# Reordering the work of a hybrid mLSTM / HGRN2 layer inside its time slots

## The chip, the cores and the metric

The kernel runs on the 8 cores of one Trainium2 chip. Each core takes one of the 8 prompts and 16 of the 128 sampled sequences, with all weights of its own; the cores exchange nothing. The metric is the device time of one execution in microseconds, taken on the slowest core.

## The reference, cut to what matters

One layer of a decoder: a norm, one large input projection, two recurrent mixers side by side (each evaluated in chunks), and an output projection with a residual and a last norm.

```python
proj = rmsnorm(x, g_norm) @ w_in                 # 1024 -> 7 x 1024
xm, zm, om, fh, qh, ih, zh = split(proj)
# mLSTM, 4 heads, state C (128 x 256) and n (128)
xc = silu(causal_conv(xm));  q, k = xc @ w_q, xc @ w_k;  v = xm @ w_v
ig, lf = gates([q, k, v] @ w_gate)
hm = layernorm(mlstm_scan(q, k, v, ig, lf, C0, n0, m0)) * sigmoid(om)
hm = (hm + m_skip * xc) * silu(zm)
# HGRN2, 8 heads, state S (128 x 128)
logf = log(lb + (1 - lb) * sigmoid(fh));  kh = (1 - lb) * sigmoid(-fh)
oh = rmsnorm(hgrn2_scan(silu(qh), kh, ih, logf, S0)) * silu(zh)
y = rmsnorm(x + concat([hm, oh]) @ w_out)
```

A prompt has 2048 tokens; a sampled sequence has 8 and starts from a given state.

## The kernel before

**Passes and stages.** A core works through its 17 tiles of 128 tokens in two passes: p = 0 has tiles 0 to 7 of the prompt, p = 1 has tiles 8 to 15 and, as tile 8 of the pass, the 128 tokens of the 16 sampled sequences. `units(p)` groups the tokens for the projections: two units of 512 in the first pass, three of 384 in the second. Each pass has three stages: HGRN (`hgrn(p)`, 8 heads), mLSTM (`mlstm(p)`, 4 heads), and the output (`out_proj(p)`). Each of the five engines has a hand-written program of its own, and semaphores tie them together. At the end of a stage SyncE and POOL wait until all have ended it (`stage_end`), so a load that stands behind `stage_end` on SyncE's queue waits for the last engine.

**Slots of HGRN.** A head has 8 slots, one for each tile of the prompt. In a slot TensorE (PE in the profile) does the scores of a tile, then the *fillers* that the table `FILL[p][s]` names for the slot, then the tile's output and state update (`output`). A filler is a projection of a unit of tokens: f, q and z belong to the next HGRN head, x is the input of the mLSTM, c is its convolution. VectorE (DVE) does in each slot `update`, then `mask`, then what `between0` or `between1` gives: `sums` (a scan of the log forget gates), `centre` (subtracts the sums at mid-tile), `kmod` and `qmod` (the decayed keys and queries, which the scores of the next head need), `xm` (copies x out of its bank), `squares`, `mix`. ScalarE (ACT) does `forget`, `logf`, `exps` (needs `centre`), `query` and `zgate` (both copy a projection out of its bank with a SiLU), `key_halves`, `kmt`, `conv_silu`, `out_copy`, `post`. GpSimd (POOL) does `decays`, `qmodf`, `squares`, `normed` and issues the weight loads (`load_w`).

**Banks.** The projections of HGRN take their PSUM banks in turn from a ring of four, `ringD` (banks 0, 1, 2 and 6). TensorE, which works in order, waits until the reader of the fourth take before has emptied the bank. In the second pass the takes of a head are, in order: two updates of the sampled state, f0, f1; f2, two more updates; x0, x1; x2, q0; q1, q2; one score matrix of the sampled tokens, c0, z0; c1, z1; z2, c2.

**Slots of the mLSTM.** A pass has 32 slots A (4 heads h of 8 tiles i) and a few more to finish. TensorE does in a slot: `m_scores`, `tok` (v and k of the next head's tile), at some slots `qk`, the z and o projections that `zo_groups(p, A)` gives, at some `m_tr`, in the second pass the sampled state (`s_inter` and others), and `m_out`. VectorE: `s_update`, `m_update`, `m_mask`, `stats`, `tok`, `qk`, then `divisors` and `gating`. What follows a unit's last tile is spread over later slots by `post_steps`, d slots later: `divisors` (d = 1, VectorE, five tiny instructions), `roots` and `hidden` (2, POOL), `skips` (3, POOL) and `m_tr` (3, TensorE), `gating` (4, VectorE: `t1` with the o gate, then two `t2` with the skip), `m_mix` (5, POOL, with the z gate). z and o are kept for three units in the first pass and for four in the second, so ScalarE takes z out of its bank only after `m_mix` of the unit three (four) before, and o after that unit's `t1`. In the second pass `s_decay(gi)` on POOL scales four sampled states of 128 x 256 in one instruction, every second slot, and `s_sums(h)` on VectorE takes 16 columns out of a bank.

**Loads on POOL's queue.** Weights of two blocks, 512 KB, are loaded ahead by `load_w`; `m_loads(p, A)` gives the slot, one behind the last use of the blocks that they replace. `load_out(p, hf)` loads half of `w_out`, in two transfers of 1024 KB each. In the first pass both halves are issued ahead of slot 0. The output stage of the first pass begins with `y_first(0)` and `y_first(1)` in slot 32; a tile's half of y is 16 matmuls, 8 over the HGRN half (`y_part(p, i, hf, 0)`) and 8 over the mLSTM half (`y_part(p, i, hf, 1)`, which needs `m_mix` of the tile's unit). Behind tiles 0 to 5, TensorE's next work is `norm(1, 0)`, the transposes of the first x tile of the second pass, and SyncE loads that tile only behind `stage_end`.

## Time and profile before

| | |
|---|---|
| runs | 1026.53 us median of 3 (1024.46 to 1029.27) |
| the profiled execution | 1028.02 us, span of its slowest core (core 3) 1026.5 us |
| spans of the 8 cores | 1010.0 to 1026.5 us, granted TensorE clock 0.939 to 0.947 |
| busy share of the span | PE 84%, DVE 63%, ACT 50%, POOL 42% |

The rest of the time of an execution, 1.5 us, lies around the span. TensorE's clock has two levels, 1.2 and 2.4 GHz; "PEclk" is the share of full speed that was granted. "idle before" is how long the engine stood still just ahead of an instruction, and "<-" names what ended the wait. All rows below are of core 3.

### The profile page before, as it was taken

To read this page: it belongs to the slowest core of one execution; us is meant where nothing else is said; L and a number is where in the kernel's file an instruction comes from. 1 tells how busy PE (TensorE), PEld (TensorE's weight loads), DVE (VectorE), ACT (ScalarE), POOL (GpSimd) and SP (SyncE) were. 2 spreads that over 40 slices of the span, in tenths; PEclk is the share of its full clock that TensorE was granted. 3 is DMA by queue.
4 is the path that set the end of the run, shared out by engine and by line. 5 is a ranking of instruction groups with operands and counts; after the bars stand their busy time and mean duration, and the time that the engine had idled before them with its cause. 6 is when DMAs were issued, how large, how long until landed. Compare 5 with 4: busy or idle time off the path is not lost.

```text
span 1026.5 us, 21899 instructions; the slowest of 8 cores (1010.0 to 1026.5 us)
## 1 busy us (share of the span) xinstructions
PE 860.8 (84%) x5358; PEld 478.1 (47%) x5358; DVE 650.0 (63%) x1422; ACT 510.4 (50%) x982; POOL 430.9 (42%) x568
## 2 busy tenths in 40 slices
PE   3789999998879787899999988898865868786896
PEld 2346544444444443344456665656443534443343
DVE  4325577667356577467337888878555687778435
ACT  3444455565355454164556676666444545343042
POOL 5032354444213455321206666656433365565500
PEclk9899899999889898899999999999896999898899
DMA  9364123222119523364162454555415646242844
GB/s 223 48 150 79 22 46 57 44 43 42 22 16 163 90 43 63 137 237 182 28 124 57 116 126 109 125 125 127 107 53 125 160 132 145 74 124 83 196 138 164
DMA packets 78802, 106.32 MB, mean 104 GB/s; under 512 B 4731, under 2 KB 63739, under 8 KB 78558
## 3 DMA queue, kind: packets, MB, share of 16 engines
q0 software_dynamic: 16960, 39.85, 24.8%
q1 hardware_dynamic: 61726, 65.08, 19.8%
q8 instruction: 53, 0.87, 0.3%
q14 instruction: 63, 0.52, 0.2%
HBM read 117.78 MB, written 26.98 MB: 141 GB/s over the span
## 4 chain that ended last, share of the span: by engine, by line
PE 55%; DVE 16%; issue 12%; DMA 6%; ACT 6%; POOL 3%; DVEq 1%; POOLq 0%; ACTq 0%; SPq 0%
PE bank L677 23%; PE bank L662 10%; PE bank L723 4%; DMA s_wr<-w_seq 3%; PE bank L709 3%; PE bank L774 2%; DMA s_xtH<-x 2%; DVE s_t1t L1501 1%; PE bank L473 1%; DVE s_KM L1647 1%; DVE s_AC L1621 1%; ACT s_A L1089 1%; DVE s_t1t L1506 1%; DVE s_st L1465 1%; DVE s_Et L1629 1%
## 5 line engine op out<-in xcount | busy, mean ns | idle before, releaser
L677 PE MATMUL bank<-s_xnT,s_wr 128*128 128x384 bf16 (+1 forms) x1920 | 402.7, 359 | 45.0 <-DVE s_XA L1606 11.4
L677 PEld LDWEIGHTS bank<-s_xnT,s_wr 128*128 128x128 bf16 x1920 | 182.0, 100 | 204.3 <-issue 76.2
L1676 DVE SCALAR_TENSOR_TENSOR s_SG<-s_SG,s_Rt,bank 128x128 f32<-128x128 f32 x128 | 43.8, 342 | 95.2 <-PE bank L755 81.0
L1971 POOL TENSOR_TENSOR s_SQ<-s_Oh 128x384 bf16<-128x384 f32 (+1 forms) x40 | 39.5, 987 | 103.2 <-ACT s_Oh L1154 71.8
L1952 POOL TENSOR_TENSOR s_QMf<-s_A,s_Rt 128x256 f32<-128x256 f32 x64 | 39.4, 646 | 94.8 <-ACT s_Rt L1102 79.8
L1914 POOL DMA_DIRECT2D s_wr<-w_seq x60 | 35.6, 594 | 73.8 <-PE bank L677 53.7
L1621 DVE TENSOR_TENSOR_SCAN s_AC<-s_msk,s_A 128x384 f32<-128x384 bf16 (+1 forms) x40 | 45.1, 1147 | 31.2 <-ACT s_A L1089 31.2
L994 ACT ACTIVATE s_Cd<-s_CF,s_DECb 128x257 bf16<-128x257 f32 x60 | 30.8, 513 | 60.3 <-DVE s_CF L1449 59.4
L2094 POOL TENSOR_TENSOR s_XA<-s_t1t,s_zb 128x768 bf16<-128x768 f32 (+1 forms) x20 | 37.1, 1854 | 53.2 <-DVE s_t1t L1506 43.0
L723 PE MATMUL bank<-s_wr,s_xnT 128*128 128x512 bf16 x272 | 59.0, 379 | 0.0
L1283 ACT ACTIVATE s_junk<-s_Y 128x512 bf16<-128x512 f32 x34 | 21.4, 630 | 73.8 <-POOLq L315 43.1
L1982 POOL TENSOR_TENSOR s_On<-s_Oh,s_ssh 128x384 bf16<-128x384 f32 (+1 forms) x40 | 45.1, 1131 | 28.7 <-ACT s_ssh L1167 25.5
L1647 DVE SCALAR_TENSOR_TENSOR s_KM<-s_A,s_AC 128x384 bf16<-128x384 f32 (+1 forms) x40 | 41.4, 1062 | 21.9 <-ACT s_AC L1109 21.9
L774 PE MATMUL bank<-s_SG,s_QMf 128*128 128x128 f32 x240 | 54.2, 308 | 0.6
L1990 POOL TENSOR_TENSOR s_Sst<-s_Sst,s_P 128x256 f32<-128x256 f32 x64 | 49.9, 808 | 8.1 <-DVE s_Sst L1718 8.0
L1667 DVE TENSOR_TENSOR s_ATsb<-bank,s_cmask 128x128 bf16<-128x128 f32 x128 | 36.2, 283 | 23.4 <-PE bank L755 22.9
L1449 DVE SCALAR_TENSOR_TENSOR s_CF<-s_CF,s_DECb,bank 128x257 f32<-128x257 f32 x64 | 30.8, 481 | 27.5 <-PE bank L537 26.3
L774 PEld LDWEIGHTS bank<-s_SG,s_QMf 128*128 128x128 f32 x240 | 36.9, 194 | 11.4 <-issue 1.5
L1962 POOL TENSOR_TENSOR s_QMf<-s_QS,s_QMf 128x512 f32<-128x512 bf16 (+2 forms) x40 | 41.5, 1055 | 0.6
L723 PEld LDWEIGHTS bank<-s_wr,s_xnT 128*128 128x128 bf16 x272 | 26.6, 98 | 32.0
L709 PE MATMUL bank<-s_XA,s_dg 128*128 128x512 bf16 (+2 forms) x160 | 35.3, 343 | 7.3 <-ACT s_QS L1071 6.8
L1862 DVE TENSOR_TENSOR s_Y<-bank,s_Y 128x512 f32<-128x512 f32 x34 | 23.1, 688 | 27.1 <-PE bank L662 14.7
(273 smaller groups left out, 1923.6 us busy)
## 6 DMA issues: line engine op xcount, KB each, us to landing
s_wr<-w_seq POOLq DMA_DIRECT2D x60, 512.0 KB, 6.3
s_Y<-x SPq DMA_DIRECT2D x17, 512.0 KB, 6.1
y<-s_Y SPq DMA_DIRECT2D x17, 512.0 KB, 2.7
s_Sst<-sS SPq DMA_DIRECT2D x16, 512.0 KB, 5.3
sSo<-s_Sst SPq DMA_DIRECT2D x16, 512.0 KB, 5.1
s_Cst<-sC SPq DMA_DIRECT2D x16, 512.0 KB, 4.5
sCo<-s_Cst SPq DMA_DIRECT2D x16, 512.0 KB, 3.2
s_xtO<-x SPq DMA_DIRECT2D x9, 512.0 KB, 4.9
```

What stands on the lines that cost most here:

```text
L662: m = e.matmul(banks[b][:, :], lhsT=src_[:, kc % 8, i * 128:(i + 1) * 128], rhs=wo[:, (kc + 8) % 16, :], start=kc == 0, stop=kc == 15)
L677: m = e.matmul(banks[b][:, 0:n], lhsT=wr[:, slot, k, :], rhs=xnT[:, k, c0:c0 + n], start=k == 0, stop=k == 7)
L709: m = e.matmul(banks[b][:, 0:n], lhsT=dg[kc % 2][:, j, :], rhs=XA[:, kc, c0 + j + 1:c0 + j + 1 + n], start=j == 0, stop=j == 3)
L723: m = e.matmul(banks[b][:, :], lhsT=xnT[:, k, i * 128:(i + 1) * 128], rhs=wr[:, s0_:s0_ + 4, k, :], start=k == 0, stop=k == 7)
L774: m = e.matmul(banks[bo][:, oc], lhsT=QMf[h % 2][:, cs], rhs=SG[:, h, :], start=False, stop=True)
L1621: e.tensor_tensor_scan(out=AC[:, c0:c0 + n], data0=msk64[:, c0:c0 + n], data1=A3[:, c0:c0 + n], initial=0.0, op0=ALU.mult, op1=ALU.add).th ...
L1647: e.scalar_tensor_tensor(out=KM[h % 2][:, c0:c0 + n], in0=A1[:, c0:c0 + n], scalar=1.0, in1=AC[:, c0:c0 + n], op0=ALU.add, op1=ALU.mult).t ...
L1676: e.scalar_tensor_tensor(out=SG[:, h, :], in0=SG[:, h, :], scalar=Rt[h % 2][:, i:i + 1], in1=banks[ringU.of("u", p, h, i)][:, 0:128], op0= ...
L1962: e.tensor_tensor(out=QMf[h % 2][:, c0:c0 + n], in0=QS[:, c0:c0 + n], in1=QMf[h % 2][:, c0:c0 + n], op=ALU.mult).then_inc(*g_chain.up(p, h ...
L1971: e.tensor_tensor(out=SQ[:, 0:t1 - t0, :], in0=Oh[:, o:o + t1 - t0, :], in1=Oh[:, o:o + t1 - t0, :], op=ALU.mult).then_inc(*g_post.up(p, h ...
L1982: e.tensor_tensor(out=On[u % 2][:, 0:t1 - t0, :], in0=Oh[:, o:o + t1 - t0, :], in1=ssh[:, h % 2, t0:t1].unsqueeze(2).to_broadcast([128, t1 ...
L1990: m = e.tensor_tensor(out=Sst[hf][:, b0:b0 + 2, :], in0=Sst[hf][:, b0:b0 + 2, :], in1=P16[h % 2][:, 8 * hf + b0:8 * hf + b0 + 2].unsqueeze ...
```

## The change

It moves work between slots and splits a few instructions. No arithmetic is added or removed, except that some instructions become two or four over the same data.

1. HGRN, second pass: the fillers are dealt out anew; x2 has a slot of its own, and slot 7 gets three. `xm` of x0 goes ahead of `centre` on VectorE; on ScalarE `exps` goes behind `kmt` of the third unit, and `conv_silu` and the third `query` go to slot 5.
2. HGRN, first pass: `centre` and `exps` one slot later, `kmod` from slot 5 to 6, both `qmod` in slot 7, `xm` in two slots, `key_halves` in slot 7; on POOL the second `normed` ahead of `decays`.
3. mLSTM: o ahead of z in `zo_groups`; the `t2` half of `gating` becomes `gating2`, one slot later (d = 5); `divisors` ahead of both; `s_sums` at the end of slot 1 of a head in place of the start of slot 2; `s_q` ahead of `divisors`; on ScalarE the copy of v ahead of the state.
4. mLSTM, POOL: `roots` and `hidden` ahead of `s_decay` and `m_mix`; `s_decay` in four instructions in place of one, `m_mix` in two; in the first pass `load_out(0, 1)` in slot 13 in place of ahead of slot 0. The loads of `m_loads` move with z: in the first pass from slots 1, 3, 9, 10, 12, 17, 19, 25, 26, 28 to 3, 4, 9, 11, 12, 19, 20, 25, 27, 28, in the second from 4, 5, 9, 12, 14 to 5, 6, 9, 13, 14.
5. End of the mLSTM, first pass: the HGRN half of y of tiles 0 to 3 in slots 28 to 31, of tiles 4 and 5 in slot 32; the mLSTM half of tiles 0 and 1 in slot 33, of 2 and 3 in slot 34.

```diff
-                [["f0", "f1"], ["f2"], ["x0", "x1"], ["x2", "q0"], ["q1", "q2"], ["c0", "z0"], ["c1", "z1"], ["z2", "c2"]]]
+                [["f0", "f1"], ["f2"], ["x0", "x1"], ["x2"], ["q0", "q1"], ["c0", "q2"], ["c1", "z0"], ["z1", "z2", "c2"]]]
-            every = [(k, c, w) for k in range(1, 4 * nu) for c in range(2) for w in "zo"]
+            every = [(k, c, w) for k in range(1, 4 * nu) for w in "oz" for c in range(2)]
...
+                    if p == 0 and 28 <= A < 32:
+                        y_open(p, A - 28)
+                    elif p == 0 and A == 32:
+                        y_open(p, 4)
+                        y_open(p, 5)
+                    elif p == 0 and A == 33:
+                        y_part(p, 0, 0, 1)
+                        y_part(p, 1, 0, 1)
...
+                    if p == 0 and A == 34:
+                        y_part(p, 2, 0, 1)
+                        y_part(p, 3, 0, 1)
...
-                for part in range(2):
-                    for i in range(4 if p == 0 else 3, 6):
+                for part in range(1 - p, 2):
+                    for i in range(4 - p, 6):
                         y_part(p, i, 0, part)
...
+                    if A > 0 and h2 < 3:
+                        tok(p, h2 + 1, i2)
                     if A < 32:
                         m_state(p, h, i)
-                    if A > 0 and h2 < 3:
-                        tok(p, h2 + 1, i2)
...
                         elif s == 4:
                             if p == 1:
                                 kmt(p, h, 2)
-                                if nx:
-                                    for u in range(nu):
-                                        query(p, h + 1, u)
-                            else:
+                            if nx:
+                                exps(p, h + 1)
+                            if p == 0:
                                 out_copy(p, h, 0)
+                            elif nx:
+                                query(p, h + 1, 0)
+                                query(p, h + 1, 1)
                         elif s == 5:
-                            if nx and p == 0:
-                                query(p, h + 1, 0)
+                            if p == 1:
+                                conv_silu(p, h, 0)
+                            if nx:
+                                query(p, h + 1, 2 * p)
...
-                            conv_silu(p, h, p)
+                            if nx and p == 0:
+                                key_halves(p, h + 1, 0)
+                            if p == 0:
+                                conv_silu(p, h, 0)
...
-                        if i2 == 1:
-                            s_sums(h2)
...
                     if p == 1 and A < 32 and i == 0:
                         s_q(h)
-                        s_mask(h)
+                    for want, step in ((1, divisors), (5, gating2), (4, gating)):
+                        for hh, u, d in post_steps(p, A):
+                            if d == want:
+                                step(p, hh, u)
+                    if p == 1 and A < 32:
+                        if i == 0:
+                            s_mask(h)
+                        elif i == 1:
+                            s_sums(h)
...
                 elif s == 3 and h < 7:
                     sums(0, h + 1, 1)
-                    centre(0, h + 1)
                 elif s == 4:
+                    if h < 7:
+                        centre(0, h + 1)
                     xm(0, h, 0)
...
+                elif s == 6:
+                    if h > 0:
+                        mix(0, h - 1, 1)
                     if h < 7:
                         kmod(0, h + 1, 0)
                         kmod(0, h + 1, 1)
...
+                elif s == 7:
                     squares(0, h, 0)
                     if h < 7:
                         qmod(0, h + 1, 0)
-                elif s == 7 and h < 7:
-                    qmod(0, h + 1, 1)
+                        qmod(0, h + 1, 1)
...
                         sums(1, h + 1, 2)
+                    xm(1, h, 0)
+                    if h < 7:
                         centre(1, h + 1)
-                    xm(1, h, 0)
...
                         if s == 4:
+                            if h > 0 and p == 0:
+                                normed(p, h - 1, 1)
                             if nx:
                                 decays(p, h + 1)
-                            if h > 0:
+                            if h > 0 and p == 1:
                                 normed(p, h - 1, 1)
...
+                for c in range(2):
+                    m = e.tensor_tensor(out=XA[:, 2 * h + c, c0:c0 + n], in0=tv[:, c, :], in1=zv[:, c, :], op=ALU.mult)
...
+                for b_ in range(4):
+                    m = e.tensor_tensor(out=Cst[gi % 3][:, b_, :], in0=Cst[gi % 3][:, b_, :],
+                                        in1=DECb[:, h, 8 + 4 * g + b_:9 + 4 * g + b_].to_broadcast([128, 256]), op=ALU.mult)
...
-                if p == 0:
-                    load_out(0, 1)
...
+                    if p == 0 and A == 13:
+                        load_out(0, 1)
...
+                    for hh, u, d in steps:
+                        if d == 2:
+                            roots(p, hh, u)
+                            hidden(p, hh, u)
                     if p == 1 and i % 2 == 0 and A < 30:
                         s_decay(A // 2 + 1)
```

## Rows read from the trace of the kernel before

**Rows 1.** Windows: start:end, us; busy us of PE, PEld, DVE, ACT, POOL; granted clock

```profile
174.79:198.64 23.85, 21.72 (x135) 11.38 (x135) 17.28 (x34) 14.21 (x23) 11.58 (x13) 1.00 0.27 45
579.37:607.11 27.74, 24.93 (x203) 16.67 (x202) 22.73 (x54) 18.39 (x36) 17.80 (x23) 1.00 0.52 118
...
401.20:439.70 38.50, 29.03 (x128) 12.18 (x129) 20.32 (x44) 9.11 (x21) 16.71 (x20) 0.82 0.46 143
...
785.40:953.30 167.90, 125.42 (x824) 70.12 (x825) 130.10 (x312) 76.61 (x169) 94.51 (x112) 0.93 0.49 123
```

**Rows 2.** Waits of PE in HGRN, first pass, 78:246: us, times, longest

```profile
PE bank L740 <- POOL s_On L1982: 6.8, 6, 1.2
```

**Rows 3.** Timeline (start, us) of POOL and DVE, one head there

```profile
196.33 1.49 POOL L1982 TENSOR_TENSOR s_On<-s_Oh,s_ssh 128x512 bf16<-128x512 f32 x1
...
175.98 2.29 POOL L1962 TENSOR_TENSOR s_QMf<-s_QS,s_QMf 128x512 f32<-128x512 bf16 x2
...
176.75 2.07 DVE L1658 TENSOR_TENSOR s_QM<-s_QS,s_A 128x512 bf16<-128x512 bf16 x1
...
179.21 0.68 DVE L1658 TENSOR_TENSOR s_QM<-s_QS,s_A 128x512 bf16<-128x512 bf16 x1
```

**Rows 4.** Timeline of PE and ACT, one head of HGRN, second pass

```profile
593.15 2.76 PE L677 MATMUL bank<-s_xnT,s_wr 128*128 128x384 bf16 x16 [1.71 <-DVE s_XA L1606]
...
597.85 0.81 PE L709 MATMUL bank<-s_XA,s_dg 128*128 128x384 bf16 x4 [1.08 <-ACT s_QS L1071]
...
603.30 2.03 ACT L1180 ACTIVATE s_Sb<-s_Sst 128x1024 bf16<-128x1024 f32 x2
```

**Rows 5.** Timeline of PE, mLSTM, first pass

```profile
336.02 0.59 PE L515 MATMUL bank<-s_wr,s_XA 128*128 128x256 bf16 x2 [3.50 <-DMA s_wr<-w_seq]
...
336.62 3.27 PE L677 MATMUL bank<-s_xnT,s_wr 128*128 128x512 bf16 x8
...
349.65 3.55 PE L677 MATMUL bank<-s_xnT,s_wr 128*128 128x512 bf16 x8 [2.82 <-ACT s_v L968]
...
378.05 1.89 PE L677 MATMUL bank<-s_xnT,s_wr 128*128 128x512 bf16 x8 [2.50 <-ACT s_v L968]
```

**Rows 6.** Timeline of ACT and DVE at the second of these waits

```profile
348.73 0.51 ACT L994 ACTIVATE s_Cd<-s_CF,s_DECb 128x257 bf16<-128x257 f32 x1 [2.48 <-DVE s_CF L1449]
...
346.77 1.42 DVE L1506 SCALAR_TENSOR_TENSOR s_t1t<-s_t1t,s_mlnh,s_xst 128x512 f32<-128x512 f32 x2 [0.17 <-DVE s_t1t L1501]
```

**Rows 7.** Timeline of POOL, same stage, and landing times of its loads

```profile
308.58 0.56 POOL L1914 DMA_DIRECT2D s_wr<-w_seq  x1 [3.06 <-PE bank L515]
...
DMA to landing us min/median/max: 5.1/5.8/27.1
```

**Rows 8.** Timeline of PE and POOL, end of the mLSTM, first pass

```profile
439.71 0.61 PE L445 MATMUL bank<-s_identb,s_xsbO 128*128 128x128 bf16 x8 [0.85 <-DVE s_xsbO L1338]
...
427.74 2.13 POOL L2094 TENSOR_TENSOR s_XA<-s_t1t,s_zb 128x1024 bf16<-128x1024 f32 x1 [3.43 <-DVE s_t1t L1506]
```

**Rows 9.** Waits of PE, mLSTM, second pass, 785.4:953.3: us, times, longest

```profile
PE bank L545 <- DVE s_sTsb L1438: 10.9, 5, 4.9
PE bank L582 <- DVE s_sTs L1514: 10.2, 4, 4.5
PE bank L677 <- DVE s_snout L1547: 5.1, 3, 1.9
PE bank L677 <- DVE s_Cst L1539: 5.1, 3, 3.1
PE bank L677 <- ACT s_v L968: 4.7, 6, 1.1
```

**Rows 10.** Timeline of DVE, POOL and PE, mLSTM, second pass

```profile
872.66 1.79 DVE L1481 SCALAR_TENSOR_TENSOR s_w<-s_numh,s_tokS 128x3 f32<-128x3 f32 x1
...
872.54 1.89 POOL L2104 TENSOR_TENSOR s_Cst<-s_Cst,s_DECb 128x1024 f32<-128x1024 f32 x1
...
848.95 0.16 DVE L1481 SCALAR_TENSOR_TENSOR s_w<-s_numh,s_tokS 128x3 f32<-128x3 f32 x1
```

More of the change, by code:

```diff
@@ L672, in y_first @@
                 y_part(p, i, 0, 0)
+            def y_first(p, i):
+                y_open(p, i)
                 y_part(p, i, 0, 1)
@@ L867, in out_proj @@
             def out_proj(p):
-                done = 2 if p == 0 else 3
-                for i in range(done, 4 if p == 0 else 3):
-                    y_part(p, i, 0, 0)
-                    y_part(p, i, 0, 1)
-                for part in range(2):
-                    for i in range(4 if p == 0 else 3, 6):
+                for part in range(1 - p, 2):
+                    for i in range(4 - p, 6):
                         y_part(p, i, 0, part)
@@ L1233, in hgrn @@
                                 out_copy(p, h, 0)
-                            if nx:
-                                exps(p, h + 1)
                         elif s == 4:
@@ L1249, in hgrn @@
                                 query(p, h + 1, 1)
-                            if nx:
+                            if nx and p == 1:
                                 key_halves(p, h + 1, 0)
                             if p == 1:
-                                conv_silu(p, h, 0)
+                                conv_silu(p, h, 1)
                             if nx:
@@ L1502, in gating, with gating2 @@
                                        op0=ALU.add, op1=ALU.mult).then_inc(*v_out.up(p, h, u, "t1"))
+            def gating2(p, h, u):
+                _, n, _, _ = units(p)[u]
+                t1v = t1t[:].rearrange("p c n -> p (c n)")[:, 0:2 * n]
+                xv = xst[:].rearrange("p c n -> p (c n)")[:, 0:2 * n]
                 e.wait_ge(*v_out.at(p, h, u, "t1"))
@@ L1584, in mlstm @@
                         tok(p, h + 1, 8)
-                    for hh, u, d in post_steps(p, A):
-                        if d == 1:
-                            divisors(p, hh, u)
-                        elif d == 4:
-                            gating(p, hh, u)
                     if p == 1 and A < 32 and i == 0:
                         s_q(h)
-                        s_mask(h)
+                    for want, step in ((1, divisors), (5, gating2), (4, gating)):
[7 more added lines that the diff above has]
+                            s_sums(h)
             def diag(p, kc):
@@ L1743, in between0 @@
                         kmod(0, h + 1, 1)
-                elif s == 6:
-                    if h > 0:
-                        mix(0, h - 1, 1)
+                elif s == 7:
                     squares(0, h, 0)
@@ L2093, in m_mix @@
                 e.wait_ge(*a_zo.at(p, k, 1, "z"))
[L2094 to L2095 removed]
+                tv = t1t[:].rearrange("p c n -> p (c n)")[:, 0:2 * n].rearrange("p (c n) -> p c n", c=2)
+                zv = zb[:, sl].rearrange("p (c n) -> p c n", c=2)
+                for c in range(2):
+                    m = e.tensor_tensor(out=XA[:, 2 * h + c, c0:c0 + n], in0=tv[:, c, :], in1=zv[:, c, :], op=ALU.mult)
+                m.then_inc(*g_out.up(p, h, "mix", u))
             def s_decay(gi):
@@ L2139, in mlstm @@
                     for hh, u, d in steps:
-                        if d == 2:
-                            roots(p, hh, u)
-                            hidden(p, hh, u)
-                        elif d == 3:
+                        if d == 3:
                             skips(p, hh, u)
```

22 lines of the change are left out of this document (7 added, 15 removed).

## The prediction

> **What bounds the kernel now.** I read the page first: PE is busy for 84% of the span and the chain that ended last runs mostly through PE, so what counts is where PE stands still and why. Then I read the windows by stage, the waits of PE in each stage, and the timelines around the longest ones. The reader should see three things.
>
> A head of HGRN takes 23.85 us in the first pass with PE busy for 21.72, and 27.74 us with 24.93 in the second [rows 1]: 2.1 and 2.8 us of idle per head, and the pattern repeats from head to head. The mLSTM of the second pass is the loose stage: 167.90 us, PE busy 125.42, DVE busy 130.10, clock 0.93. No engine fills it; each slot waits for DVE or ACT in turn. The third thing is contention. A `divisors` instruction on 128x3 numbers takes 0.16 us when POOL is quiet and 1.79 us when a POOL instruction of 1.89 us began just ahead of it; the two end together [rows 10]. The same shows in HGRN: `qmod` of 128x512 takes 0.68 us alone and 2.07 us over POOL's `qmodf` [rows 3]. So a long POOL instruction holds back a short DVE one, and everything behind it in DVE's order.
>
> **HGRN, first pass.** In slot 5 PE waits for the second `normed`, 6.8 us in 6 heads, 1.1 us each [rows 2], because on POOL that instruction (1.49 us [rows 3]) stands behind `decays`, which waits for `exps`. Ahead of `decays` it runs in POOL's idle time and the wait goes. Of the 2.13 us of idle per head the rest, 1.0, is mostly at slots 3 to 5, where `mask` and the bank copies queue behind the chain of `centre`; one slot later `centre` comes behind `mask` and this too should mostly go. What is new: `kmod` and both `qmod` now end just ahead of the next head's scores, which need them. Per head I take 1.1 + 0.6 gained and 0.4 given back there: 1.3, over 7 heads 9 us. Bounds: nothing removed but the wait for `normed`, and one `qmod` held at its full 2.07 - 0.68 = 1.4 us in each head, cancels it (-7 + 10 = +3 us); all idle gone is 7 x 2.1 = -15.
>
> **HGRN, second pass.** PE waits twice per head [rows 4]: 1.71 us for the copy of x0, whose bank q1 takes, and 1.08 us for the first `query`, whose bank c0 takes. `xm` ahead of `centre` frees the first bank in time. But the second wait is the end of a chain (f2, forget, log, three scans, centre, exps, query) that starts in slot 1 and is not made shorter: `xm` ahead of `centre` adds about what `kmt` ahead of `exps` takes away. So PE reaches the wait earlier and waits longer, until the same moment. In the new order of takes q2 gets the bank of q0, and c0 now goes before it. What stands behind the moment of release was c0, z0, c1, z1, z2, c2; it becomes q2, c1, z0, z1, z2, c2: one projection (2.76/2 = 1.38 us) more and one convolution (0.81) less, +0.57 us. In slot 7 ACT's `zgate` of z1 now waits for a matmul of that slot, and the two copies of the sampled states (2.03 us [rows 4]), for which `hs_out` waits, are queued behind it: up to 0.4 us more, 0.1 to 0.2 taken. I take +0.7 per head, +5 us over 7 heads. Bounds: if the release comes earlier than I think, both waits go, 7 x -2.8 = -20; if z1 delays `hs_out` in full, +7.
>
> **mLSTM, first pass.** In slot 9 PE waits 3.50 us for weights [rows 5]. Their load was issued at 308.58 and landed 27.1 us later, against a median of 5.8 for its kind [rows 7], because four transfers of 1024 KB from `load_out` stand ahead of it on the same queue. Two of them move to slot 13, where no load is due for six slots. The first load is issued two slots later, some 7 us by the 28.4 us between the last two rows of [rows 5], which are 8 slots apart; with half the traffic ahead it lands after some 14 us, near 330, ahead of 336. After the wait 8 matmuls take 3.27 us in place of 1.89 [rows 5]: the clock had fallen. Gain 3.5 + 1.4 = 4.9. The two waits of 2.82 and 2.50 us for `s_v` [rows 5] come from ACT's order: the copy of v stands behind the state, the state waits 2.48 us for DVE's `m_update`, and that stands behind `gating` (1.42 us for its `t2` half alone) [rows 6]. With v first the bank is free in time, and with `gating2` a slot later `m_update` is not late. Gain 2.8 + 1.7 (the 3.55 against 1.89 behind the wait) + 2.5 = 7.0. o ahead of z matters only because z waits for `m_mix`, which would have shown once the weights are in time: cover, no term. The sum is 11.9; I take 11.5. Bounds: 4 (the weights or the two waits alone) and 13.
>
> **Its end.** Four HGRN halves of y, up to 4 x 1.89 = 7.6 us of PE work by the like of [rows 5], go into slots 28 to 31. PE's idle in that stretch is 38.50 - 29.03 = 9.5 us [rows 1]. But PE is not what ends the stretch: it stands at 439.71 waiting for the first x tile of the second pass, and that load waits for the end of the stage, which is the last `m_mix` at 427.74 + 2.13 = 429.9 [rows 8]. PE reaches the same place up to 7 us earlier and waits there, in place of 0.85. DVE's and POOL's chain to the last `m_mix` (divisors, roots, hidden, transposes, t1, t2, mix) is no shorter. So: 0, between -2 (DVE's slots get lighter by the split of `gating`) and +2: behind such a wait the clock can fall, as it did behind the 3.50 us wait [rows 5], which cost 1.4 us for 8 matmuls. By the Trainium skill (TensorE: Matmul & The Clock Gate, What's actually happening) the gate sets the clock by how busy PE has been, so a longer idle is itself a cost: this speaks against the edit, and its sum would be +2 in place of 0.
>
> **mLSTM, second pass.** The waits of PE add up to 36.0 us in the five lines of [rows 9]. `s_snout` 5.1: `s_sums` is done a slot earlier, before `m_update` and `mask`; all gone. `s_v` 4.7: v ahead of the state; 4 gone. `s_sTs` 10.2 in 4 waits: `s_q` ahead of the `divisors`; the first (4.5) has no `divisors` before it and shrinks only because its POOL instruction is in quarters; 5 of 10.2. `s_Cst` and `s_sTsb`, 16.0 in 8 waits: DVE late by `gating` plus held `divisors` in one slot; the split takes them apart; half, 8. The clock is 0.93 here; with waits of 3 us gone I add 2. Together 24. What comes back: the work of DVE does not shrink, and it was busy 130.1 of 167.9 us; slots in which DVE has `divisors`, `t1`, a kT copy and the five steady instructions will be bound by it, and POOL's four quarters are longer in sum than the one. I take back a quarter: -18. Bounds: -8 (only `s_sums` and v, with new waits for the rest), and -32 (PE's idle down to about 10).
>
> By the Trainium skill (SBUF — State Buffer, Who interferes with whom) a DVE instruction with two SBUF inputs and a POOL instruction that reads SBUF exclude one another, and the second one waits until the first has ended; by this rule, which [rows 10] bear out, quarters of `s_decay` hold DVE for a quarter of 1.89 us at most, but each of five `divisors` can meet another one.
>
> **Sum.** -9 + 5 - 11.5 + 0 - 18 = -33.5. The profiled execution took 1028.0 us, 1.5 above the median of the runs: 1028.0 - 33.5 - 1.5 = **993 us**.
>
> **Rivals.**
> *Both waits of the second HGRN go* (0.15): c0 and the copies fit ahead of `query`, which comes earlier than the chain says because ACT has less in front of it. For: the queue of ACT has slack. Against: the last log starts right behind f2. Then -15 in place of +5: 973.
> *DVE gives most of it back* (0.27): the mLSTM of the second pass becomes bound by DVE, -8, and the keys and queries of the first HGRN come late, 0 in place of -9. For: 130.1 us of DVE; `qmod` held for 2.07. Sum 5 - 11.5 - 8 = -14.5: 1012.
> *Slower* (0.05): the two `kmod` and two `qmod`, now right ahead of the scores that need them, are each held by POOL (`squares`, `qmodf`) for 1.4 us, the 2.07 - 0.68 of [rows 3]; the scores wait 5.6 us per head, less the 1.1 gained. For: one of them is held so now. Against: POOL's work there is 2.29 us and cannot hold four. It decides from 3.5 us per head, since the other terms give -24.5 and 7 x 3.5 = 24.5; at 4.5 the time is 1026.5 - 24.5 + 31.5 = 1033.
> *The edits do nothing there* (0.03): each wait removed is replaced by the next: 1026.
> My forecast has 0.50.
>
> **How the numbers follow.** What tells a change from none is about 0.5%, 5 us. The likeliest case alone spans 984 to 1003. For 8 in 10 the range takes in most of both neighbours: 974 to 1013. Faster: 0.50 + 0.15 + 0.27 = 0.92; same 0.03; slower 0.05.
>
> **What would show it.** First HGRN: a head at 22.5 us, no wait for `s_On`, a small new wait of the scores for `s_QM` or `s_KZ`. Second HGRN: a head at 28.4 us and one wait of about 2 us ahead of a projection in slot 5, released by `s_QS`; a head under 27 us proves me wrong. First mLSTM: no wait for `s_wr<-w_seq`, landing under 10 us, slots 0 to 27 some 11 us shorter. Its end: PE idle for about 6 us ahead of the transposes L445. Second mLSTM: 150 us, no wait for `s_snout`, few for `s_v`, `divisors` never above 0.8 us. The prediction fails if DVE's busy time in that stage stays at 130 us with a stage under 140, or if the stage does not fall below 160.

## The result, and the profile after

The changed kernel takes 1015.04 us (median of 14 runs) against 1026.32 us before: ratio 0.988, 95% interval 0.986 to 0.990, some 12 us faster. The forecast was 993, its range ended at 1013. The direction held and the size did not: a third of the gain came. In some executions of any of these kernels the cores show a lower granted clock and take some per cent longer; every ratio leaves these executions out, while the times are medians of all of them unless said otherwise.

The traces of all eight cores can be cut at the same instructions. `m_update` is DVE's line with `s_CF`, one per slot of the mLSTM; heads are counted from their first scores. Medians of the 8 cores, in us, worked out from the start times in the traces:

| stretch | before | after | t2 early (below) | forecast of the change |
|---|---|---|---|---|
| HGRN 1, head 0 to head 7 | 177.1 | 170.7 | 170.6 | -9 |
| head 7 to first `m_update` | 55.4 | 56.9 | 57.4 | |
| mLSTM 1, 31 slots | 105.2 | 116.4 | 101.2 | -11.5 |
| last `m_update` to last `m_mix` | 13.8 | 18.6 | 12.7 | 0 |
| HGRN 2, head 0 to head 7 | 193.2 | 195.5 | 195.4 | +5 |
| mLSTM 2, 31 slots | 157.1 | 134.8 | 134.5 | -18 |

The two HGRN passes and the second mLSTM pass moved in the direction forecast, each by a size of its own. The first mLSTM pass with its end went the other way: +16 us where -11.5 stood. The windows of core 3 say the same (start:end, us; busy us of PE, PEld, DVE, ACT, POOL; granted clock; DMA share; GB/s). Of after: a head of each HGRN pass, the 31 slots and the end of the first mLSTM, and the second mLSTM, which answer to [rows 1]:

```profile
173.17:196.22 23.05, 21.58 (x135) 11.46 (x136) 16.95 (x35) 13.98 (x22) 10.68 (x12) 1.00 0.30 47
582.12:610.23 28.11, 25.45 (x204) 16.49 (x202) 21.75 (x52) 18.68 (x35) 18.87 (x23) 1.00 0.51 116
299.22:415.25 116.03, 99.81 (x547) 48.82 (x546) 71.46 (x209) 52.30 (x119) 52.50 (x73) 0.94 0.47 75
415.25:442.23 26.98, 18.32 (x71) 7.14 (x69) 9.57 (x20) 4.93 (x11) 9.73 (x13) 0.81 0.50 182
787.47:931.14 143.67, 124.28 (x842) 70.22 (x840) 114.45 (x316) 78.16 (x172) 101.42 (x168) 0.95 0.57 147
```

The 31 slots and the end of before, core 3, for the third and fourth line:

```profile
308.43:416.13 107.70, 88.51 (x517) 45.51 (x516) 74.30 (x211) 51.46 (x119) 50.10 (x65) 0.91 0.56 87
416.13:439.71 23.58, 21.03 (x99) 9.19 (x98) 9.21 (x18) 4.94 (x11) 9.50 (x11) 0.96 0.53 196
```

What holds the slots now is a wait that before hardly had (0.3 us in 2 there). Waits of PE in the first mLSTM pass, after (us, times, longest):

```profile
PE bank L562 <- POOL s_hn L2108: 10.2, 24, 2.1
PE bank L671 <- POOL s_XA L2120: 5.6, 2, 3.4
PE bank L545 <- DVE s_sTsb L1452: 4.3, 6, 1.4
```

L562 is `m_tr`, the transposes of h; s_hn is POOL's `hidden`. The waits for weights and for `s_v` of [rows 5] are gone as forecast; the load that had landed after 27.1 us [rows 7] is no more, and the longest landing of its kind in the whole run is 12.2 us, where the text had under 10:

```profile
DMA to landing us min/median/max: 5.1/6.2/12.2
```

One such place in the timeline of after (start, us). L1495 and L1502 are the first and last of the `divisors` of a unit, L1524 is `t2` of the unit before it, L2120 its `m_mix`, L2096 `roots` and L2108 `hidden` of the new unit:

```profile
321.50 0.15 DVE L1495 SCALAR_TENSOR_TENSOR s_w<-s_numh,s_tokS 128x4 f32<-128x4 f32 x1
322.30 0.16 DVE L1502 SCALAR_TENSOR_TENSOR s_w<-s_w,s_mv 128x4 f32<-128x4 f32 x1
322.48 1.41 DVE L1524 SCALAR_TENSOR_TENSOR s_t1t<-s_t1t,s_mlnh,s_xst 128x512 f32<-128x512 f32 x2
324.11 2.27 POOL L2120 TENSOR_TENSOR s_XA<-s_t1t,s_zb 128x512 bf16<-128x512 f32 x2 [8.35 <-DVE s_t1t L1524]
326.98 1.04 POOL L2096 TENSOR_TENSOR s_w<-s_w,s_mhalf 128x4 f32<-128x4 f32 x1
328.21 2.16 POOL L2108 TENSOR_SCALAR s_hn<-s_numh,s_w 128x256 bf16<-128x256 f32 x4 [0.19 <-POOL s_w L2096]
328.90 0.27 PE L562 MATMUL bank<-s_identb,s_hn 128*128 128x128 bf16 x2 [0.89 <-POOL s_hn L2108]
332.40 3.13 PE L690 MATMUL bank<-s_xnT,s_wr 128*128 128x512 bf16 x8
```

`roots` could start at 322.5 and starts at 326.98, behind `m_mix`, which itself had waited for `t2`, and one load issue of 0.64 us. PE takes the transposes in pairs as `hidden` delivers them, and then 8 matmuls need 3.13 us in place of 1.89: the granted clock of 332.4 to 335.6 is 0.61, so it is at its lower level for most of the time. In the first pass units are four slots apart, so `t2` with d = 5 of one unit falls into the slot with d = 1 of the next.

### The profile page after: what moved, and what is told of

The parts are those of the page before. It is cut to its first block, busy times and chain, and to the rows that moved or that the text cites. A ratio compares the mean times of both kernels' runs of the same rounds, so it can differ in the third digit from the quotient of the medians.

```text
span 1011.5 us, 21921 instructions; the slowest of 8 cores (1002.3 to 1011.5 us)
## 1 busy us (share of the span) xinstructions
PE 862.4 (85%) x5312; PEld 478.3 (47%) x5358; DVE 622.4 (62%) x1422; ACT 512.4 (51%) x982; POOL 442.7 (44%) x636
## 4 chain that ended last, share of the span: by engine, by line
PE 57%; DVE 12%; issue 12%; ACT 7%; DMA 5%; POOL 5%; DVEq 1%; ACTq 0%; POOLq 0%; SPq 0%
PE bank L690 23%; PE bank L671 11%; PE bank L736 4%; PE bank L787 2%; DVE s_KM L1666 2%; DMA s_xtH<-x 2%; PE bank L473 1%; ACT s_Sb L1189 1%; PE bank L722 1%; POOL s_hn L2108 1%; PE bank L515 1%; POOL s_XA L2120 1%; PE bank L545 1%; DVE s_st L1479 1%; PE bank L586 1%
## 5 line engine op out<-in xcount | busy, mean ns | idle before, releaser
L690 PE MATMUL bank<-s_xnT,s_wr 128*128 128x384 bf16 (+1 forms) x1889 | 398.1, 359 | 29.9 <-ACT s_QS L1080 11.6
L2120 POOL TENSOR_TENSOR s_XA<-s_t1t,s_zb 128x384 bf16<-128x384 f32 (+1 forms) x40 | 39.6, 1009 | 69.0 <-DVE s_t1t L1524 69.0
L1666 DVE SCALAR_TENSOR_TENSOR s_KM<-s_A,s_AC 128x384 bf16<-128x384 f32 (+1 forms) x40 | 43.7, 1118 | 21.9 <-ACT s_AC L1118 21.9
L2003 POOL TENSOR_TENSOR s_On<-s_Oh,s_ssh 128x384 bf16<-128x384 f32 (+1 forms) x40 | 44.0, 1109 | 28.4 <-ACT s_ssh L1176 25.5
L1686 DVE TENSOR_TENSOR s_ATsb<-bank,s_cmask 128x128 bf16<-128x128 f32 x128 | 36.3, 283 | 24.1 <-PE bank L768 23.4
L1983 POOL TENSOR_TENSOR s_QMf<-s_QS,s_QMf 128x512 f32<-128x512 bf16 (+2 forms) x40 | 45.2, 1148 | 0.6
L1014 ACT ACTIVATE s_numh<-bank 128x257 f32<-128x257 f32 x68 | 25.6, 383 | 37.1 <-PE bank L548 22.5
L2131 POOL TENSOR_TENSOR s_Cst<-s_Cst,s_DECb 128x256 f32<-128x256 f32 x64 | 39.9, 653 | 9.4 <-DMA s_Cst<-sC 9.4
L787 PEld LDWEIGHTS bank<-s_SG,s_QMf 128*128 128x128 f32 x240 | 36.9, 194 | 11.6 <-issue 1.4
```

The costliest lines, as they stand in the source:

```text
L690: m = e.matmul(banks[b][:, 0:n], lhsT=wr[:, slot, k, :], rhs=xnT[:, k, c0:c0 + n], start=k == 0, stop=k == 7)
L787: m = e.matmul(banks[bo][:, oc], lhsT=QMf[h % 2][:, cs], rhs=SG[:, h, :], start=False, stop=True)
L1666: e.scalar_tensor_tensor(out=KM[h % 2][:, c0:c0 + n], in0=A1[:, c0:c0 + n], scalar=1.0, in1=AC[:, c0:c0 + n], op0=ALU.add, op1=ALU.mult).t ...
L1983: e.tensor_tensor(out=QMf[h % 2][:, c0:c0 + n], in0=QS[:, c0:c0 + n], in1=QMf[h % 2][:, c0:c0 + n], op=ALU.mult).then_inc(*g_chain.up(p, h ...
L2003: e.tensor_tensor(out=On[u % 2][:, 0:t1 - t0, :], in0=Oh[:, o:o + t1 - t0, :], in1=ssh[:, h % 2, t0:t1].unsqueeze(2).to_broadcast([128, t1 ...
L2120: m = e.tensor_tensor(out=XA[:, 2 * h + c, c0:c0 + n], in0=tv[:, c, :], in1=zv[:, c, :], op=ALU.mult)
```

## The experiments

The times are medians of each kernel's runs, the ratios are to the kernel before on the same chip, with a 95% interval. The experiments ran on three chips, on which the kernel before took 1027.2 to 1031.0 us, so two kernels are compared by their ratios or by their stage times. Stage times are medians of 8 cores, cut as above.

### t2 early, in the first pass only (e1_t2_early)

```
for want, step in ((1, divisors), (4, gating), (4, gating2)) if p == 0 else (
                   (1, divisors), (5, gating2), (4, gating)):
```

> The changed kernel with one edit: in the first pass t2 (gating2) stands right behind t1 again, in the slot of gating; the second pass keeps the split. Where the traces of before and after differ most is the first mLSTM pass: from the first to the last m_update (31 slots) it grew from 105.2 to 116.4 us (medians of the 8 cores), against a forecast of 11.5 less. Theory A: t2 a slot later lands in the slot of the next unit's divisors, so on POOL m_mix (2.27 us) stands ahead of that unit's roots and hidden, and PE waits for the transposes of h (10.2 us in 24 waits, new) with half clock behind some of them. Then this kernel has 31 slots in 101 to 104 us, no such waits, and the whole is 11 to 15 us faster than the changed kernel: near 1001 (ratio to before 0.976). Rival B: the loss comes from the order o, z or from v ahead of the state, or from m_mix in two instructions; then t2 back makes under 3 us of difference, 31 slots stay above 113 us, and the time is 1012 to 1016.

995.94 us, ratio 0.968 (0.966 to 0.971). The 31 slots take 101.2 us, and the end falls from 18.6 to 12.7 too. One edit is worth 20 us; theory A holds for the slots. The same place in its trace: `m_mix` ends at 322.08, ahead of the end of the `divisors`, so `roots` waits for these alone, and the transposes wait for nothing.

```profile
318.19 1.41 DVE L1524 SCALAR_TENSOR_TENSOR s_t1t<-s_t1t,s_mlnh,s_xst 128x512 f32<-128x512 f32 x2 [0.17 <-DVE s_t1t L1514]
319.81 2.27 POOL L2120 TENSOR_TENSOR s_XA<-s_t1t,s_zb 128x512 bf16<-128x512 f32 x2 [5.41 <-DVE s_t1t L1524]
321.73 0.37 DVE L1495 SCALAR_TENSOR_TENSOR s_w<-s_numh,s_tokS 128x4 f32<-128x4 f32 x1
323.06 1.04 POOL L2096 TENSOR_TENSOR s_w<-s_w,s_mhalf 128x4 f32<-128x4 f32 x1 [0.40 <-DVE s_w L1502]
326.96 0.61 PE L562 MATMUL bank<-s_identb,s_hn 128*128 128x128 bf16 x8
```

Its windows on core 3, 31 slots and end: the clock of the slots is 1.00, against 0.94 in after and 0.91 before.

```profile
297.86:399.05 101.19, 94.01 (x554) 47.33 (x553) 75.16 (x210) 53.08 (x119) 52.61 (x73) 1.00 0.56 89
399.05:420.29 21.24, 14.28 (x62) 5.82 (x61) 9.09 (x18) 4.95 (x11) 9.78 (x13) 0.92 0.61 223
```

### The mirror: the late t2 alone, put into the kernel before (e16_before_t2_late)

`gating` is split and `t2` put at d = 5 for p == 0. In the second pass `t2` stays right behind `t1`, and where `divisors` and `gating` share a slot the `divisors` now go first.

```
+for want, step in ((1, divisors), (5, gating2), (4, gating)) if p == 0 else (
+                   (1, divisors), (4, gating), (4, gating2)):
```

> The kernel before with one edit: in the first mLSTM pass t2 is taken out of gating and put a slot later, behind the next unit's divisors. It is the mirror of the t2 edit. If the late t2 alone is the cause, it costs here what it costs in the changed kernel or more, since z is ahead of o here and waits for the later m_mix: 31 slots 118 to 125 us in place of 105.2, end 18 us, time 1042 to 1050. If it needs the other edits (y halves in slots 28 to 34, v ahead), under 6 us.

1042.81 us, ratio 1.013 (1.010 to 1.016): slower by 13 us, 31 slots 119.3, end 19.0. The 31 slots of the second pass take 155.4 us against 157.1, so the loss is not there. The late `t2` costs by itself. Here it shows as another wait, since z stands ahead of o: ACT's copy of z waits for `m_mix`, the state behind it is late, and PE waits for `s_Cd`. Waits of ACT, then of PE, in its first mLSTM pass:

```profile
ACT s_zb L980 <- POOL s_XA L2098: 28.7, 5, 6.4
```

```profile
PE bank L548 <- ACT s_Cd L994: 12.3, 6, 2.7
```

### The end of the first pass

Both kernels have the changed kernel's other edits. e2_end_back takes the y halves out of slots 28 to 34; e4_t2_tr_first has `t2` early and keeps the early halves, but puts `y_part(p, 0..3, 0, 1)` behind `m_tr` in slot 34.

```
 elif p == 0 and A == 32:
     y_open(p, 4); y_open(p, 5)
-elif p == 0 and A == 33:
-    y_part(p, 0, 0, 1); y_part(p, 1, 0, 1)
...
 if p == 0 and A == 34:
+    y_part(p, 0, 0, 1); y_part(p, 1, 0, 1)
     y_part(p, 2, 0, 1); y_part(p, 3, 0, 1)
```

> The changed kernel with one edit: the end of the first mLSTM pass as before (no y halves in slots 28 to 31; y_first for 0 and 1 in slot 32; the rest in out_proj). From the last m_update to the last m_mix the changed kernel takes 18.6 us against 13.8 before. Theory A: the transposes of the last unit's h are queued on PE behind y halves that wait 3.4 us for the m_mix of the unit before and then run at half clock (6.35 us for 16 matmuls against 3.6), so undoing the end gives 4 to 6 us: 14 us to the last m_mix, 31 slots 1 to 2 us shorter too as slots 28 to 31 lose their 1.9 us each; time 1008 to 1011. Rival B: the later t2 alone makes the end longer; then undoing gives nothing, since the moved y work was free, and takes back up to 4 us: 1014 to 1019.

> The changed kernel with two edits: t2 back behind t1 in the first pass, and the second halves of y 0 to 3 all behind the last transposes in slot 34 (the first halves stay in slots 28 to 32). If both costs are what theory A says (t2 11 to 15 us, transposes behind y 5 us), this is the fastest: last m_update to last m_mix 13 to 14 us and 997 to 1001 us. If the moved y halves cost by themselves (slots 28 to 32 longer than they make the end shorter), it is no better than the t2 edit alone, 1001 or above.

The first took 1013.91 us (0.986; 0.984 to 0.988), the same as the changed kernel: its end is 19.0 us. Theory A is wrong here. The long end is not made by the y halves; it too comes from the late `t2`, which e1 shows by taking it back to 12.7 us. In after, `m_mix` of unit 6 is late, 16 matmuls of y wait 3.40 us for it and then run at a granted clock of 0.56, and the last transposes stand behind them:

```profile
421.48 6.35 PE L671 MATMUL bank<-s_woA,s_XA 128*128 128x512 bf16 x16 [3.40 <-POOL s_XA L2120]
427.67 0.61 PE L562 MATMUL bank<-s_identb,s_hn 128*128 128x128 bf16 x8
```

With the y halves out of slots 28 to 34, y 0 waits for the same `m_mix` in slot 32 (3.6 us). The second kernel took 999.70 us (median of the three runs that its ratio uses; 0.972, 0.968 to 0.975), no better than `t2` early alone: 12.8 us to the last `m_mix`, and from there to the first transposes of the next stage 1.4 us more than in e1. With the late `t2`, moving y is worth nothing that these runs can tell. With `t2` early no run takes the y halves out of slots 28 to 32, so what they are worth there is not shown.

### The weights

`load_out(0, 1)` back ahead of slot 0, once in the changed kernel (e5_weights_back) and once with `t2` early (e6_weights_back2).

```
 load_out(p, 0)
+if p == 0:
+    load_out(0, 1)
...
-if p == 0 and A == 13:
-    load_out(0, 1)
```

> The changed kernel with one edit: load_out(0, 1) again right behind load_out(0, 0), ahead of slot 0, not at slot 13. In before, 31 slots of the first pass took 106.7 to 108.5 us on cores 0, 3, 4, 7 and 102.0 to 103.6 on the others, and core 3 showed the one wait of 3.50 us for weights; in the changed kernel no core differs (115.9 to 116.8). If the four loads ahead of the weights are the cause, the wait comes back on those cores and the stage grows 3 to 5 us there, time 1018 to 1020. If the slower slots of the changed kernel hide it (slot 9 is reached later), under 2 us.

> The t2 edit (e1_t2_early, measured at 995.94 us) plus load_out(0, 1) back ahead of slot 0. On the changed kernel the same undo cost nothing that the runs can tell (ratio to before 0.983 against 0.988), with a wait for weights of only 1.9 us on core 3. Theory: there the slots ahead of slot 9 were held by POOL and the weights had more time. With the t2 edit slots 0 to 8 run as in before, so the wait of 3.5 us and the half clock behind it come back on some cores, the 31 slots go from 101.2 to 104 to 106 there, and the time to 998 to 1001. Rival: the load is early enough in any case since its issue comes earlier by HGRN's gain; within 1 us of 996.

1011.31 us (0.983; 0.980 to 0.986) and 997.25 us (0.971; 0.968 to 0.973). In the first it costs nothing; it is if anything faster than the changed kernel: its 31 slots take 114.9 us against 116.4 and its end 17.3 against 18.6. Why is not shown. In the second the wait comes back on four cores, whose slots take 103.2 to 105.9 us while the others stay at 100.6 to 101.2. Core 1:

```profile
PE bank L515 <- DMA s_wr<-w_seq: 3.9, 1, 3.9
```

The slots of these four are 2.0 to 4.7 us longer than 101.2, so the forecast's 4.9 us is about the size for the core that waits longest. The slowest core's time changes by 1 to 3 us, within what the two ratios can tell apart.

### The two HGRN parts

With `t2` early, the HGRN part of the second pass undone (e7_hgrn2_back); that of the first undone (e8_hgrn1_back); and, in the kernel before, only POOL's second `normed` ahead of `decays` (e17_before_normed_first):

```
if h > 0 and p == 0:
    normed(p, h - 1, 1)
if nx:
    decays(p, h + 1)
```

> The t2 edit plus the whole HGRN part of the second pass undone (FILL row, xm behind centre, ACT's order). Forecast had this part at +0.7 us a head, the trace shows 28.11 against 27.7 us for a steady head (+0.4), 195.5 against 193.2 us over seven heads. If the part costs what the heads show, seven heads take 193.2 again and the time is 993.5 (2 to 3 us less than 995.94). If the 2.2 us come from elsewhere (what the first pass left in the queues, transfers), it stays within 1 us of 996.

> The t2 edit plus the whole HGRN part of the first pass undone. The heads show 23.05 us against 23.85, seven heads 170.6 against 177.1. If that is the part's worth, seven heads take 177 and the time is 1001 to 1003. The forecast's own figure (1.3 us a head, 9 in all) would give 1005. If the stage behind it takes the gain back (head 7 to the first m_update was 1.5 us longer after), 1000.

> The kernel before with one edit: in the first HGRN pass POOL's second normed stands ahead of decays. The forecast gave this edit 1.1 of its 1.3 us a head. If that is right a steady head takes 22.8 us in place of 23.85 and the whole is 7 us faster (1019 to 1021); if mask and the copies behind centre are next in line at the same place, the head falls by 0.3 to 0.6 only, 2 to 4 us (1023).

Second pass: 991.17 us (0.966; 0.963 to 0.968), seven heads 193.1 again. The part costs 2.3 us in the heads. First pass: 1001.36 us (0.976; 0.972 to 0.980): seven heads grow by 8.1 us, the stretch behind them shrinks by 3.4, so the part is worth about 5 us. `normed` alone: 1024.95 us (0.996; 0.994 to 0.998), 4 us; its five heads between head 2 and head 7 take 22.9 to 23.4 us, 23.0 in the mean, so in these heads it does all that the part does (23.05). Over all seven heads it gives 172.8 us and the whole part 170.7: moving `centre`, `kmod`, `qmod` and the rest takes 1.6 us more off the first head and 0.6 off the last, and most of this comes back behind head 7 (55.6 us against 56.9). Together the two stretches take 228.4 and 227.6 us, so the other moves add under 1 us. What came in place of the rest of the 2.1 us of idle are two small waits in most heads, for `mix` and for `zgate`. Waits of PE in after, HGRN 1:

```profile
PE bank L753 <- DVE s_mixB L1709: 3.1, 6, 0.6
PE bank L767 <- ACT s_ZS L1087: 2.5, 5, 0.6
```

### The second mLSTM pass, part by part

The first is e9_t2_early_both, with `t2` early in both passes, to be compared with e1_t2_early (0.968). The others start from the 991.17 us kernel (e7_hgrn2_back, ratio 0.966) and undo one thing each: `s_decay` in one instruction; ACT's copy of v behind the state; `s_sums` and `s_q` in their old places; POOL's `s_decay` and `m_mix` ahead of `roots` and `hidden`.

```
e10  one tensor_tensor on Cst[gi % 3][:], 128x1024, for the four
e11  ACT:  m_state(p, h, i)  then  tok(p, h2 + 1, i2)
e12  DVE:  s_sums(h2) ahead of m_update at i2 == 1; s_q(h) behind the post steps
e15  POOL: s_decay; m_mix; roots, hidden
```

> The changed kernel with t2 right behind t1 in both passes (the t2 edit for the second pass too). Theory of the forecast: the split takes DVE's long slot apart, and is worth about half of the second pass's gain (8 of its 24), so 31 slots of the second mLSTM pass go from 134.5 to 141 to 146 us and the time to 1002 to 1007. Rival: in the second pass too the later t2 holds m_mix ahead of roots and hidden, so bringing it back is worth something there as well, 31 slots 128 to 133, time 990 to 995; the second pass has units three slots apart, where d = 5 of one unit is d = 2 of the next, and roots and hidden are put first there, which speaks against it.

> Base: the fastest kernel so far (e7_hgrn2_back, 991.17 us: t2 early in the first pass, HGRN of the second pass as before). One edit: s_decay is one POOL instruction on 128x1024 again. 31 slots of the second mLSTM pass took 157.1 us before and 134.5 in the base; the split of gating accounts for 4.3 of it. Theory: the whole instruction holds DVE's divisors for its full 1.9 us again, 5 to 12 us back in the stage, time 996 to 1003. Rival: the quarters are longer in sum (four of 0.65 us for one of 1.9) and only move the hold about, under 2 us either way.

> Same base, one edit: on ACT the copy of v stands behind the state again, in both passes. Forecast: 7 us in the first pass, 4 in the second. The trace of the t2 edit shows otherwise for the first: slots that had a wait for s_v went from 4.1 to 3.5 us only, since DVE sets their length. So theory now: 1 to 2 us in the first pass (31 slots 102.5 to 103.5 in place of 101.2), 2 to 4 in the second, time 994 to 997. The forecast's terms would give 1002.

> Same base, one edit: DVE's s_sums and s_q stand where they stood before (s_sums ahead of m_update two slots on, s_q behind the divisors). The forecast put 5.1 us on s_sums and 5 on s_q. If both terms are right the stage goes from 134.5 to 143 to 145 us, with waits of PE for s_snout again, time 999 to 1001. If DVE gives it back (its work is the same), 2 to 4 us.

> Base e7_hgrn2_back (991.17 us). One edit: on POOL s_decay and m_mix stand ahead of roots and hidden again, as before. The first pass has no slot with both (its m_mix is in the slot before), so nothing changes there. In the second pass the undone parts so far sum to 18 us of the 22.6 that the stage gained (split of gating 4.3, quarters 3.9, v 2.3, s_sums and s_q 7.9). If this order is the rest, the stage goes from 134.5 to 137 to 140 us with waits for s_hn, time 993 to 996; if the parts only add up with each other, under 1 us.

| undone | time | ratio | mLSTM 2, 31 slots (134.5) | mLSTM 1 (101.2) |
|---|---|---|---|---|
| split of `gating` | 999.66 | 0.973 (0.971 to 0.976) | 138.7 | 101.2 |
| quarters of `s_decay` | 997.74 | 0.967 (0.963 to 0.972) | 138.4 | 101.4 |
| v ahead of the state | 995.73 | 0.965 (0.962 to 0.969) | 136.8 | 102.3 |
| `s_sums`, `s_q` early | 1000.45 | 0.970 (0.967 to 0.973) | 142.4 | 101.2 |
| `roots`, `hidden` first | 1004.94 | 0.977 (0.974 to 0.980) | 147.1 | 101.2 |

The last line is the largest, and it is the cause of the first pass's loss in another place: with `m_mix` and `s_decay` ahead of `roots`, the transposes wait again. Waits of PE in its second pass:

```profile
PE bank L562 <- POOL s_hn L2146: 10.8, 18, 2.8
```

The five add up to 31 us where the stage gained 22.6, so they are not independent. That the split needs the new order of POOL is what the waits for `s_hn` suggest; no run undoes both. Undoing v shows in the stage alone, its ratio is that of the base.

### m_mix behind hidden, and the fastest kernel

The other way out: `t2` stays late, and in the first pass `m_mix` (d = 6) stands behind `roots` and `hidden` of the next unit. That is e13_mix_behind_hidden, on the 991.17 us kernel; e14_mix_late_but_last keeps the last two units as with `t2` early.

```
roots(p, hh, u); hidden(p, hh, u)          # d == 2
if p == 0:                                 # then
    m_mix(p, hh, u)                        # d == 6, second kernel: hh < 3
```

> Same base but with t2 late in the first pass as in the changed kernel, and on POOL the first pass's m_mix one slot later, behind roots and hidden of the next unit. This takes apart the two halves of theory A: if the late t2 costs only because m_mix (2.27 us) then stands ahead of roots and hidden on POOL, this kernel has no waits for s_hn, 31 slots at 99 to 101 us, and the end 2 to 3 us longer (m_mix of the last unit one slot later): 989 to 993. If the late t2 holds the slots in another way (DVE's m_update behind divisors and t2, the copy of z that waits for m_mix), they stay above 105 us and the time above 996.

> e13_mix_behind_hidden with the last two units of the first pass (h = 3) as in the t2 edit: t2 right behind t1, m_mix with d = 5. e13 had its 31 slots in 95.8 us against 101.2, so the late t2 by itself shortens the slots once m_mix is out of the way of roots and hidden, but its end was 19.6 us against 12.7. Theory: the end is long because the y halves and the last transposes wait for a late m_mix, so with the last two early both gains stand: 96 to 98 and 12.7 to 14, time 985 to 988. Rival: PE reaches the end earlier but the last units' DVE chain is then in one piece with them and the slots' gain is in the last eight slots, 31 slots at 99 or more, time 990 to 992.

993.99 us (0.964; 0.961 to 0.967): the slots take 95.8 us, the end 19.6. Then 987.08 us (0.959; 0.956 to 0.961): 97.5 and 12.7. That is the fastest kernel of all, 4.1% under before. So with `m_mix` behind `roots` and `hidden` a late `t2` does no harm to the slots, and `m_mix` in front of them was what cost. How much of the last 5.4 us (101.2 to 95.8) is due to the late `t2` and how much to the new place of `m_mix` is not separated. Windows of core 3, slots and end, of the first:

```profile
302.69:399.53 96.84, 89.53 (x547) 47.44 (x546) 71.50 (x208) 51.44 (x119) 55.15 (x73) 0.98 0.60 94
399.53:429.10 29.57, 15.64 (x71) 6.50 (x69) 9.58 (x20) 4.13 (x11) 10.17 (x13) 0.82 0.44 154
```

and of the second:

```profile
302.86:401.35 98.49, 91.14 (x555) 48.05 (x553) 72.82 (x211) 51.43 (x119) 55.14 (x73) 0.98 0.59 94
401.35:423.89 22.54, 14.30 (x63) 5.88 (x61) 9.08 (x18) 4.18 (x11) 9.78 (x13) 0.89 0.55 206
```

## Why the prediction was wrong, step by step

**mLSTM, first pass (-11.5): the step that failed, +11.2.** The text counted what `gating2` a slot later takes off DVE's slot and stopped there. It did not follow `t2` to its reader. `m_mix` stands ahead of `roots` and `hidden` of the next unit in POOL's queue in both kernels. In before it was done in time (at one place it ends at 333.16 and `roots` starts at 334.15, behind the `divisors`). Now it cannot start until the `divisors` and `t2` are done, and `roots` and `hidden`, which have two slots from the `divisors` until PE wants them, wait behind it. All the durations were at hand (1.42 for `t2` and 2.13 for `m_mix` in [rows 6] and [rows 8]). They and the 1.04 and 2.16 us of `roots` and `hidden`, the same in the trace of before, make 6.8 us in a row behind the `divisors`, where the shorter slots of before are 2.3 to 3.4 us apart. By the Trainium skill (PSUM — Partial Sum Buffer, Engine vs sequencer instructions) the queues of ACT, DVE and GpSimd are strictly first in, first out; the row in which `roots` starts 4.5 us after it could agrees.

Without this the pass gains 4.0 us at the median, 6.5 on core 3 (107.7 to 101.2). Of its two terms the weights (4.9) had about the right size for the core that waits longest; four of the eight cores have nearly no such wait. The other term (7.0) was for v first and the late `t2` together. Undoing v costs 1.1 us, 2.5 on two cores; in one of the slots with the waits of [rows 5], 3.50 us long with `t2` early, DVE is busy for 3.0, so PE then waits for DVE. The late `t2` gave something only with `m_mix` behind `hidden`: then the 31 slots take 95.8 us, 9.4 less than before, at the price of the end.

**Its end (0): +4.8.** "DVE's and POOL's chain to the last `m_mix` is no shorter" was true and not enough: the same late `m_mix` makes it longer. PE's idle ahead of L445 is 3.0 us, not 6.

**mLSTM, second pass (-18): -22.3.** Under-sized. The 0.8 us bound on `divisors` holds on core 3 (longest 0.65) and not on cores 0, 1 and 7, where one of the 60 takes 1.10 to 1.20 us: it is held through two quarters of `s_decay` that follow each other, so the bound of a quarter of 1.89 us did not hold either. The text said that DVE's work does not shrink; its busy time did, from 130.1 to 114.5 us, because instructions that POOL holds are counted as busy as well. DVE lines of before, second mLSTM, (busy, mean ns), which answer to [rows 10]:

```profile
L1530 DVE TENSOR_TENSOR s_Kp<-s_ktS,s_bm 128x512 bf16<-128x512 bf16 x4 | 5.9, 1471 | 0.1
L1543 DVE TENSOR_TENSOR s_nd<-s_nst,s_DECb 128x16 f32<-128x16 f32 x4 | 5.1, 1269 | 0.0
```

and of after:

```profile
L1548 DVE TENSOR_TENSOR s_Kp<-s_ktS,s_bm 128x512 bf16<-128x512 bf16 x4 | 2.8, 693 | 0.4 <-issue 0.3
L1561 DVE TENSOR_TENSOR s_nd<-s_nst,s_DECb 128x16 f32<-128x16 f32 x4 | 1.0, 257 | 0.0
```

`s_nd` is the 128x16 product in `s_sums`: 1.27 us held, 0.26 after. These two lines and the `divisors` give 14.4 of the 15.6 us. By the Trainium skill (SBUF — State Buffer, Who interferes with whom) a DVE instruction with two SBUF inputs waits out a GpSimd one that reads SBUF and was issued first; the rows agree. In these rows the held time counts as DVE's. Cutting `s_decay` is the smaller part of it: in the 31 slots DVE is busy for 121.0 us before, 110.6 in the 991.17 us kernel, and 113.5 with `s_decay` whole again (medians of the cores), so most comes from where the held instructions now stand. Of the waits of [rows 9], `s_snout` is gone, `s_sTs` went from 10.2 to 2.9 and `s_sTsb` from 10.9 to 2.5; those that came or grew are 1 to 3.5 us. By the undone parts the split was worth 4.2 where the text had 8, v 2.3 where it had 4, and `s_sums` with `s_q` 7.9 where it had 10.1. The largest single edit was one that the text gave no term, `roots` and `hidden` first on POOL: 12.6 us.

**HGRN, first pass (-9): about -5.** The wait for `s_On` went as told (23.0 us a head by `normed` alone). The 0.6 for `centre` did not come, a steady head takes 23.05 and not 22.5, and 1.5 us go behind head 7. The holds of `qmod` that rival "slower" feared did not happen.

**HGRN, second pass (+5): +2.3.** Right in mechanism: one wait, 11.6 us in 7, released by `s_QS`, in front of q2 (1.64 us in the head shown below); 28.11 us a head against 28.4 told. A wait for `s_ATsb` grew that it did not name, from 0.4 to 3.7 us over the heads. Timeline of after:

```profile
600.72 1.46 PE L690 MATMUL bank<-s_xnT,s_wr 128*128 128x384 bf16 x8 [1.64 <-ACT s_QS L1080]
```

**The sum.** With `t2` early, 995.94 us: the other terms together came within 3 us of the forecast, by errors that cancel: 4 us too much gain in HGRN 1 and 7.5 in mLSTM 1, 3 too much loss in HGRN 2 and 4.5 too little gain in mLSTM 2. The nearest rival on record gave 1012, for another reason (the second mLSTM pass bound by DVE), and that reason was not seen.

## What to carry to other kernels

When a step is moved later on one engine, follow its output to the reader and write down who stands behind the reader in that engine's queue; the wait appears there, on a third engine. Compare the spacing of units with the distance of the move: the split cost 20 us with units four slots apart, where d = 5 and d = 1 fall together, and was worth 4.2 us in the second pass, with units two or three slots apart; in the first it did no harm once the readers stood in the right order. An instruction held by another engine is booked as busy here (130.1 us of DVE fell to 114.5 with the same instructions), so a busy time is no floor for a stage.

## What the runs showed of the hardware that was not expected

Short waits cost more than their length where dense work stood behind them. The changed kernel and the one with `t2` early have the same matmuls in the first mLSTM pass, but PE is busy for 118.1 us (99.81 + 18.32) in the one and 108.3 (94.01 + 14.28) in the other, at clocks of 0.94 and 0.81 against 1.00 and 0.92. In the 31 slots PE stands still for 9.0 us more and is busy for 5.8 us more. The kernel before had a mean clock as low, 0.91, and was busy for 109.5 us: there about half of what the clock lacked fell on the last 9.4 us of the slots, with a clock of 0.50 and 25 matmuls. By the Trainium skill (TensorE: Matmul & The Clock Gate, What's actually happening) the clock follows how busy PE has been, and these windows agree. And a late load is not the same on all cores: with the four transfers ahead of it, the same weights were waited for on four cores and not on the other four.
